# Depthwise convolution on TensorE: strips as the stationary operand, Toeplitz columns moving, and scratch rows stored strip by strip

## The diff under test

The two operands of the convolution matmul change places. The stationary operand becomes one channel of the 86 strips (86 columns, 256 bytes apart), and the moving operand the first 96 Toeplitz columns of that channel (64 bytes apart); the PSUM result has the 86 strips on partitions and 96 positions a channel along the row, where it had 96 used of 128 positions on partitions and 86 strips a channel along the row. The eviction reads the positions of a strip backwards, so that `cout` and `crs` hold them in rising order, with one strip a partition. The loads of stage 3 fill their partitions in rising order, and the product in stage 3 reads PSUM without reversal.

```diff
--- before.py
+++ after.py
@@ -108,7 +108,7 @@
     hgs = dt_mid("hgs", [NSEQ, HROWS, D])
     yas = dt_mid("yas", [N, 128, 8, T])
     wpt = dt_mid("wpt", [32, 256, 32])
-    crs = dt_mid("crs", [NCH, ST, NSEQ * NS, CW], F32)
+    crs = dt_mid("crs", [NCH, NSEQ * NS, ST, CW], F32)
     hs = dt_mid("hs", [NSEQ, SEQ, D], F32)
     n2s = dt_mid("n2s", [NSEQ, N2ROWS, D])
     wb_g = dt_mid("wb_g", [D, 2 * D]); wb_a = dt_mid("wb_a", [D, D]); wb_b = dt_mid("wb_b", [D, D])
@@ -162,7 +162,7 @@
         brep = al("brep", [128, D])
         hwin = [al("hwin%d" % i, [128, NSEQ * NS, 128], BF16) for i in range(2)]
         toe = [al("toe%d" % i, [128, 128, 32], BF16) for i in range(3)]
-        cout = al("cout", [128, NSEQ * NS, CW])
+        cout = al("cout", [128, ST, CW])
         s2.close()
         s12.close()
 
@@ -340,7 +340,7 @@
                     h, w = hwin[b // 4 % 2], toe[b % 3]
                     pb = bank(P8, ("conv", g))
                     for k in range(n):
-                        ins = pe.matmul(pb[:, k * 86:(k + 1) * 86], lhsT=w[:, :, c0 + k], rhs=h[:, :, b % 4 * 32 + c0 + k], start=True, stop=True)
+                        ins = pe.matmul(pb[0:NSEQ * NS, k * ST:(k + 1) * ST], lhsT=h[:, :, b % 4 * 32 + c0 + k], rhs=w[:, 0:ST, c0 + k], start=True, stop=True)
                     ins.then_inc(*P.step(("conv", g)))
 
                 for t in range(N):
@@ -674,9 +674,10 @@
                     if g % 14 == 0 and g:
                         dve.wait_ge(*CRST.upto(g // 14 - 1))
                     dve.wait_ge(*P.upto(("conv", g)))
-                    dve.tensor_tensor(out=bass.AP(cout, c, [[NSEQ * NS * CW, ST], [CW, NSEQ * NS], [1, n]]),
-                                      in0=P8.of(("conv", g))[0:ST, 0:n * 86].rearrange("p (c s) -> p s c", c=n),
-                                      in1=bass.AP(brep, b * 32 + c0, [[D, ST], [0, NSEQ * NS], [1, n]]), op=ALU.add).then_inc(*V.step(("conv", g)))
+
+                    dve.tensor_tensor(out=bass.AP(cout, c, [[ST * CW, NSEQ * NS], [CW, ST], [1, n]]),
+                                      in0=bass.AP(P8.of(("conv", g)), ST - 1, [[T, NSEQ * NS], [-1, ST], [ST, n]]),
+                                      in1=bass.AP(brep, b * 32 + c0, [[D, NSEQ * NS], [0, ST], [1, n]]), op=ALU.add).then_inc(*V.step(("conv", g)))
 
                 def vhat_(t, j):
                     dve.wait_ge(*G.upto(("vrs", t, j)))
@@ -755,9 +756,7 @@
                     g = gB[(8 * t + ob) % 3]
                     dve.wait_ge(*A.upto(("gb", t, ob)))
                     dve.wait_ge(*P.upto(("yb", t, ob)))
-
-                    dve.tensor_tensor(out=g[:].rearrange("p (a b) -> p a b", a=4), in0=bass.AP(P8.of(("yb", t, ob)), 127, [[T, 128], [128, 4], [-1, 128]]),
-                                      in1=g[:].rearrange("p (a b) -> p a b", a=4), op=ALU.mult).then_inc(*V.step(("yb", t, ob)))
+                    dve.tensor_tensor(out=g[:], in0=P8.of(("yb", t, ob))[:], in1=g[:], op=ALU.mult).then_inc(*V.step(("yb", t, ob)))
 
                 def n2_rows(t, j):
                     n = 4 * t + j
@@ -1056,7 +1055,7 @@
 
                 def conv_store(ch):
                     sp.wait_ge(*V.upto(("conv", 14 * ch + 13)))
-                    sp.dma_start(out=crs.ap()[ch], in_=cout[0:ST]).then_inc(*CRST.step(ch, 16))
+                    sp.dma_start(out=crs.ap()[ch], in_=cout[0:NSEQ * NS]).then_inc(*CRST.step(ch, 16))
 
                 def w3_load(i, w, src, c0, need):
                     sp.wait_ge(*P.upto(need))
@@ -1084,8 +1083,8 @@
                     if n > 2:
                         sp.wait_ge(*A.upto(("sr", (n - 3) // 4, (n - 3) % 4)))
                     for (p, k, s, m) in strips(q, i * T + j * 128):
-                        sp.dma_start(out=cr[n % 3][128 - p - k:128 - p, :].rearrange("p (g c) -> p g c", g=NCH),
-                                     in_=bass.AP(crs, (ST - m - k) * NSEQ * NS * CW + s * CW, [[NSEQ * NS * CW, k], [ST * NSEQ * NS * CW, NCH], [1, CW]])).then_inc(*CRL[n % 3].step(n, 16))
+                        sp.dma_start(out=cr[n % 3][p:p + k, :].rearrange("p (g c) -> p g c", g=NCH),
+                                     in_=bass.AP(crs, (s * ST + m) * CW, [[CW, k], [ST * NSEQ * NS * CW, NCH], [1, CW]])).then_inc(*CRL[n % 3].step(n, 16))
 
                 def load_x(t, j):
                     n = 4 * t + j
```

## What the kernel has to compute

```python
D_MODEL = 1024; BATCH = 16; SEQ = 4096; CV_K = 31; FFN_DIM = 2816

def depthwise_conv(x, w, b):
    """Centred depthwise conv over positions. x: (B,S,C), w: (K,C), b: (C,)."""
    ...

def conformer_conv(a, g, dw_w, dw_b, ln_g, ln_b):
    h = a * jax.nn.sigmoid(g)
    h = depthwise_conv(h, dw_w, dw_b)
    h = layer_norm(h, ln_g, ln_b)
    return jax.nn.silu(h)

def reference(x, norm1_g, w_in, ...):
    h = x
    for l in range(DEPTH):                       # DEPTH = 1
        n = rms_norm(h, norm1_g[l])
        z_u, z_v, z_a, z_g, z_ga, z_gb = jnp.split(n @ w_in[l], split_at, axis=-1)
        y_a = spatial_gating(jax.nn.gelu(z_u), jax.nn.gelu(z_v), ...) @ w_a_out[l]
        y_b = conformer_conv(z_a, z_g, ...) @ w_b_out[l]
        merged = jax.nn.sigmoid(z_ga) * y_a + jax.nn.sigmoid(z_gb) * y_b
        h = h + merged @ w_o[l]
        n = rms_norm(h, norm2_g[l])
        gate, val = jnp.split(n @ w_up[l], 2, axis=-1)
        gate = depthwise_conv(gate, ffn_dw_w[l], ffn_dw_b[l])
        h = h + (jax.nn.gelu(gate) * val) @ w_down[l]
    return rms_norm(h, final_g)
```

## Baseline

| | |
|---|---|
| median of three runs | 4488.24 us (4464.76 to 4499.91) |
| profiled execution | 4473.36 us, span 4472.3 us |
| TensorE matmul busy | 4126.6 us, 92% |
| TensorE weight load busy | 2226.7 us, 50% |
| VectorE busy | 2067.7 us, 46% |
| ScalarE busy | 1478.1 us, 33% |
| GpSimd busy | 770.8 us, 17% |
| granted clock of TensorE by core | 0.971 to 0.977 |

### Its profile

How to read it: one execution, slowest core, us unless ns; L and a number is a source line. 1 busy time by engine, 2 the same in 40 slices (tenths; PEclk the granted TensorE clock), 3 DMA queues, 4 the chain that set the end, 5 groups by cost and what they waited for, 6 DMA issues and landing times.

```text
span 4472.3 us, 65028 instructions; the slowest of 8 cores (4412.8 to 4472.3 us)
## 1 busy us (share of the span) xinstructions
PE 4126.6 (92%) x22538; PEld 2226.7 (50%) x22538; DVE 2067.7 (46%) x3834; ACT 1478.1 (33%) x2369; POOL 770.8 (17%) x864
## 2 busy tenths in 40 slices
PE   5889899999956869999989999999999999999999
PEld 2444446555522324444434455555555555555555
DVE  1222235555532434545445445555555555555554
ACT  3334422222221323333424333333333333333333
POOL 1001113323222323333333310000000000000000
PEclk9999999999978989999999999999999999999999
DMA  7566666767398786656464571111111111111101
GB/s 156 149 163 153 142 164 200 217 175 217 133 249 104 137 120 151 167 123 174 118 163 127 149 222 48 48 48 48 48 48 48 48 48 48 48 48 44 43 34 39
DMA packets 480224, 515.52 MB, mean 115 GB/s; under 512 B 382178, under 2 KB 403682, under 8 KB 462784
## 3 DMA queue, kind: packets, MB, share of 16 engines
q1 hardware_dynamic: 434256, 340.10, 30.3%
q0 software_dynamic: 45648, 171.27, 14.7%
HBM read 344.64 MB, written 196.67 MB: 121 GB/s over the span
## 4 chain that ended last, share of the span: by engine, by line
PE 79%; DMA 10%; SPq 4%; DVE 3%; issue 2%; ACT 1%; POOL 0%; DVEq 0%; ACTq 0%; POOLq 0%
PE pb L270 54%; PE pb L448 14%; PE pb L271 8%; DMA cr<-crs 4%; PE pb L343 3%; DMA hs<-xr 3%; DMA crs<-cout 3%; SPq L1108 2%; SPq L1096 1%; DMA xb<-x 1%; SPq L1087 1%; PE pb L284 0%; DVE nr L621 0%; ACT sig L500 0%; SPq L1120 0%
## 5 line engine op out<-in xcount | busy, mean ns | idle before, releaser
L800 DVE SCALAR_TENSOR_TENSOR cc<-pb,FT,cc 128x257 f32<-128x257 f32 (+1 forms) x1408 | 584.2, 478 | 407.3 <-ACT cc L577 406.0
L270 PE MATMUL pb<-n2w,wgt 128*128 128x257 bf16 x4928 | 640.5, 274 | 3.8 <-DVE actf L822 3.8
L448 PE MATMUL pb<-wdn,actf 128*128 128x512 bf16 x2816 | 610.4, 379 | 0.0
L270 PE MATMUL pb<-n2w,wvl 128*128 128x512 bf16 x2464 | 591.7, 380 | 1.8 <-DVE cc L800 1.8
L270 PEld LDWEIGHTS pb<-n2w,wgt 128*128 128x128 bf16 x4928 | 482.4, 98 | 139.9 <-issue 4.0
L448 PEld LDWEIGHTS pb<-wdn,actf 128*128 128x128 bf16 x2816 | 275.4, 98 | 332.4
L867 POOL TENSOR_TENSOR rstd<-ms,mhalf 128x1 f32<-128x1 f32 (+1 forms) x144 | 88.2, 613 | 1907.1 <-DVE ms L860 1314.5
L575 ACT ACTIVATE cc<-pb,FT 128x256 f32<-128x256 f32 x352 | 199.3, 566 | 509.1 <-PE pb L271 509.1
L270 PEld LDWEIGHTS pb<-n2w,wvl 128*128 128x128 bf16 x2464 | 241.1, 98 | 220.5 <-issue 2.0
L270 PE MATMUL pb<-cboT,wB 128*128 128x512 bf16 x896 | 220.2, 387 | 103.3 <-DMA cboT<-sr 103.3
L270 PE MATMUL pb<-nT,wGB 128*128 128x512 bf16 x896 | 229.1, 398 | 65.2 <-DVE gA L752 65.2
(11 more groups left out here) (133 smaller groups left out, 5509.8 us busy)
## 6 DMA issues: line engine op xcount, KB each, us to landing
crs<-cout SPq DMA_DIRECT2D x16, 2064.0 KB, 11.4
nT<-nts SPq DMA_DIRECT2D x32, 1024.0 KB, 8.3
toe<-wpt SPq DMA_DIRECT2D x32, 1024.0 KB, 6.9
xr<-x SPq DMA_DIRECT2D x64, 512.0 KB, 5.2
hs<-xr POOLq DMA_DIRECT2D x64, 512.0 KB, 6.1
hr<-hs SPq DMA_DIRECT2D x64, 512.0 KB, 3.3
out<-hr POOLq DMA_DIRECT2D x64, 512.0 KB, 2.9
xb<-x SPq DMA_DIRECT2D x15, 2048.0 KB, 16.4
```

The lines of the kernel that those rows point to most:

```text
L270: pe.matmul(ps, lhsT=lhsT(kb), rhs=rhs(kb), start=(kb == 0), stop=False)
L448: ins = pe.matmul(pb[:], lhsT=actf[:, (NFB * t + fb) % NA, j * 128:(j + 1) * 128], rhs=wdn[fb // 8][:, fb % 8, half * T:(half + 1) * T], s ...
L800: dve.scalar_tensor_tensor(out=c[:, a:b], in0=ps[:, lo:lo + b - a], scalar=w, in1=c[:, a:b], op0=ALU.mult, op1=ALU.add).then_inc(*V.step(key))
```

## Timing with the edit

The changed kernel is slower by 12%: it took 5017.2, 5018.4 and 5029.8 us, the ratio to the kernel before is 1.12, 95% interval 1.1141 to 1.1259.

A forecast was written before the change was run, and what follows sets the result against it. TensorE was taken to bound the second stage, with convolution matmuls on its path; a pace of 111 instead of 147 ns saves 37 us, store and loads zero. Between full and half effect: 4456 us, range 4410 to 4515.

The forecast's parts named there:

- I take these together as zero: Store of 86 long rows instead of 96 (VectorE waits 54.6 us) and third-stage row loads (199.7 us): no net effect.
- the short matmuls are paced by their load: Second stage: 147 ns between convolution matmuls was taken as set by their 148 ns weight load.
- 111 ns: Pace of convolution matmuls after the change, set by 96 strided moving columns at 1.16 ns each, instead of 147.
- 37 us of gain: Second stage: 1024 convolution matmuls, each 36 ns sooner, were to save 37 us.
- the load was priced by the column: Convolution's weight load: 1.16 ns a strided column, so 86 columns were to take 100 ns instead of 148.
- forecast 600: VectorE's eviction of 480 instead of 430 row elements: 558 to perhaps 600 ns, 10 us more, little on the path.
- The strongest alternative: Convolution's moving operand sets the pace, 164 ns or more: 18 to 30 us later, about 4512 us; slower by over 1%: 0.18.
- The loads of the scratch tensor in stage 3: Third-stage row loads, VectorE waiting 199.7 us: keep 256-byte pieces but read neighbours; counted within the zero.

## Afterwards

### Why the prediction was wrong

The forecast was 4456 us, range 4410 to 4515: a small gain from faster convolution matmuls, and nothing from the rest. The kernel took 5017 to 5030 us, 12% more.

**The main cause: a store spread over two DMA engines instead of sixteen.** Every 64 channels the convolution's result is stored from SBUF, and the next eviction into that single buffer waits for the store. The change made the stored tile 86 partitions instead of 96. The trace shows 1.9 DMA engines busy during a store instead of 14.7, and 45.6 us instead of 12.1 for the last store of the same 2064 KB. VectorE waited 541.7 us for it instead of 54.6, 487 us more, and TensorE waited 486.6 us for VectorE's evictions. With the changed kernel's store alone issued as 80 and 6 partitions the ratio to the kernel before was 1.0028 (1.0003 to 1.0054); with the old kernel's store alone issued as 86 and 10 partitions that kernel took 4929.95 us, in one execution, instead of 4466.4 to 4490.3. The Trainium skill, "DMA: Bandwidth & Descriptors", section "Why a DMA increments its semaphore by 16 and not by 1", gives the count: the largest number up to 16 that divides the slowest dimension, for 86 two. The traces agree for 96 and 86; other counts than these, and 80 with 6, were not run alone.

**The step that failed: "I take these together as zero".** The prediction named the store, its 86 rows instead of 96, and VectorE's wait of 54.6 us for it, and then put it at zero with no working of its own. It should have asked how the rows are dealt to the engines: 96 rows on sixteen engines are six each, 86 on two are 43 each. The mean store took 43.6 us instead of 11.7, and 15 stores with a wait behind them cost 15 x 31.9 = 479 us, close to the 487 measured. The last store holds up the start of the third stage: TensorE's first waits there sum to 48.3 us instead of 10.9, so 37 us of the 52 lost in that stage. Over all eight cores they are 44 to 48 us after and 10 to 14 before, 40 to 44 in the old kernel with the store of 86 and 10, and 13 to 17 in the changed kernel with the split store. The other 15 us of that stage were not traced to one wait, and its length differs by up to 53 us between cores of the kernel before.

**What the wait did to the clock.** In the convolution's stage TensorE's granted clock fell from 0.99 to 0.77 of full speed. TensorE was idle 486.7 of 1100 us there, in waits of up to 37 us. This timeline row of the changed kernel shows seven projection matmuls right after such a wait:

```profile
790.86 3.15 PE L270 MATMUL pb<-wv,nT 128*128 128x512 bf16 x7 [36.38 <-DVE cout L678]
```

They take 3.15 us at a granted clock of 0.50, which is the lower of its two levels, 1.2 GHz; seven of them in the kernel before, at a clock of 1.00, took 1.69 us:

```profile
762.08 1.69 PE L270 MATMUL pb<-wv,nT 128*128 128x512 bf16 x7
```

Over the stage TensorE was busy 33 us longer for the same number of matmuls. In the changed kernel with the split store, at a clock of 0.98, it was busy 16.8 us longer than before, so at most about half of the 33 us is the clock's. So the 506 us of the stage are 473 us of idle time and 33 us of slower or added work; the clock is a small follower of the wait, not a cause.

**The second failed step: "the short matmuls are paced by their load".** The prediction worked out 147 ns from one convolution matmul to the next and took it for the 148 ns of the weight load. The sum was misread: it counted 224 groups as standing alone, where the matmuls stand in 176 unbroken series, and the recorded starts inside them lie 160 ns apart in the mean; the one group of five that the prediction timed gave 161 ns, which it named and did not follow. That 147 equals the load's 148 is chance. With 96 instead of 128 stationary columns in the old kernel the load rose to 253 ns, and the starts stayed 160 ns apart, with the time unchanged (0.9996, 0.9974 to 1.0018). In the changed kernel with the split store the starts lie 166 ns apart; reading its 96 moving columns as adjacent elements (wrong values, the same sizes) took that to 132 ns, while reading the stationary ones so took it only to 160, though the load fell from 227 to 132 ns. So the moving operand, one element every 256 bytes before and every 64 after, sets most of the pace. The pace did not fall to 111 ns but rose by 6, and where 37 us of gain were forecast all of the change but the store cost 0.28%, some 13 us. Those are 28 us more in the second stage and 16 us less in the third (means of eight cores). On the slowest cores 8 us of the second stage's 28 are the convolution matmuls' own busy time (201.2 us instead of 193.2) and 11 us TensorE's waits for VectorE's eviction (24.7 instead of 13.4); the rest, and the third stage's gain, were not traced. The Trainium skill has a rule that points this way, in "Advanced Engine Details and Errata", section "SBUF Cachelines": reads that stay in one 16-byte line run at full rate, and a different line at each read is penalised; the fall from 166 to 132 ns agrees with it, where only the step between the moving columns changed.

**The third: the load was priced by the column.** 86 columns were to take 86 x 1.16 = 100 ns; they took 227. At the old 64-byte step too fewer columns took longer (128 columns 148 ns, 96 columns 253 ns). The Trainium skill, "TensorE: Matmul & The Clock Gate", section "Weight-path perf modes — Fast Weight Load (FWL) and DoubleRow", says that the fast load is on for exactly 128 columns that aren't FP32; the rows agree with it. The longer load cost next to nothing: the old kernel with 96 stationary columns took the same time.

**What was right.** VectorE's eviction went from 558 to 606 ns (forecast 600). The strongest alternative named in the prediction, that the moving operand sets the pace and costs 18 to 30 us, was right in its mechanism and its sign. Its size was not: it priced ten more columns at 1.7 ns each, 17 ns a matmul, and the starts moved apart by 6 ns; so its time of 4512 us comes near the 4476.9 to 4499.2 us of the kernel with the split store partly by luck. What the prediction did not name was the store's engine count. The loads of the scratch tensor in stage 3 were taken as unchanged, and nearly were: VectorE waited 211.6 us for those reads after and 199.7 before.

### What to carry to other kernels

Before a tile is turned so that another dimension lies on partitions, look at the partition count of every DMA that touches it: in these runs 96, and 80 with 6, spread over the engines, and 86 did not, at 3.8 times the landing time. Where one buffer's store gates the next writes, a longer landing can be paid nearly in full: here 31.9 us more a store brought 32.5 us more of VectorE's wait behind each (487 / 15), and TensorE stood still for almost all of it once the PSUM banks were full. The DMA share of a stretch in which the store is alone tells the number of engines. Whether a load or a stream paces short matmuls is not told by a duration that happens to equal the distance between them; read the distance from the recorded starts, then lengthen one of the two and see.

### What the runs showed of the hardware that was not expected

- With the old kernel's store issued as 86 and 10 partitions of 22 KB, a store took 37.3 to 43.7 us beside 10.0 to 14.9 us for 96 such partitions in one DMA: leaving ten partitions out of a DMA made it about three and a half times longer.
- Weight loads in records: 128 columns, contiguous 100 ns, 64 bytes apart 148 ns; 96 columns, 64 bytes apart 253 ns; 86 columns, 256 bytes apart 227 ns and contiguous 132 ns. A load record of 253 ns fitted a distance of 160 ns between the starts of matmuls, so loads overlap one another or the matmuls, and their duration is no price.
- With strided moving columns the starts of the convolution's matmuls lay 160 ns apart for 86 columns 256 bytes apart and 166 ns for 96 columns 64 bytes apart, both with a median of 165 ns; 96 contiguous ones came at 132 ns, with a 236 ns load. How the distance depends on the number of columns was not measured.
